# Weight rounding three units ahead at the end of each unit, with earlier column-sum copies, later gates and alternating attention row halves

## The edit

In the mixers and the dense mixer the preparation of a unit moves: ScalarE now rounds unit n + 3 as soon as unit n has been used, ahead of its work on the second tile of unit n, and VectorE makes the rest behind the tiles of unit n (in layer 1's units 0 to 4 ahead of the hooks, from unit 5 behind them). In layer 1 the column sums of a tile are copied as soon as the tile is done, those of unit 0 before the variance is known, and the last addition to the second tile comes behind the rounding. The gates of layer 1 run one unit later (TensorE after unit 2; ScalarE and VectorE in units 2 and 3). `unit_x` comes at the end of a unit instead of its head and, in the dense mixer's first chunk, in units 0, 2, 4 and 5. TensorE signals the first tile of unit 1 ahead of `mean_square_of(1)`, and it alternates the two 64-row halves in scores and states. SPLIT is 3 and AHEAD is 2.

```diff
                     pe.wait_ge(kd_read[l], 2)
-                    for par in range(2):
-                        r = slice(DK * par, DK * par + DK)
-                        for n, (t, h) in enumerate((t, h) for t in range(2) for h in range(par, HEADS, 2)):
-                            mm = pe.matmul(ps[4 + par][:, P * n:P * n + P], kg[r, h // 2, P * t:P * t + P],
-                                           proj[r, TQ + h // 2, P * t:P * t + P], start=True, stop=True)
-                        mm.then_inc(score_done[l], 1)
+                    for n, (t, pair) in enumerate((t, pair) for t in range(2) for pair in range(PAIRS)):
+                        for par in range(2):
+                            r = slice(DK * par, DK * par + DK)
+                            mm = pe.matmul(ps[4 + par][:, P * n:P * n + P], kg[r, pair, P * t:P * t + P],
+                                           proj[r, TQ + pair, P * t:P * t + P], start=True, stop=True)
+                            if n == 2 * PAIRS - 1:
+                                mm.then_inc(score_done[l], 1)
...
+                    for t in range(LAST // 2):
+                        for h in range(HEADS):
+                            for par in range(2):
+                                mm = head_state(2 * t + par, h, ps[6 + par], t * 256)
+                                if t == LAST // 2 - 1 and h == HEADS - 1:
+                                    mm.then_inc(ds_done[l], 1)
...
-                hooks = {1: gates, 5: turn_kv, 6: scores, 7: states, 8: outputs, 9: mean_squares}
...
                         split_product(ps[(2 * u + half) % 4][:, 0:wide], tiles[:KT // 2], True, False)
+                        mm = split_product(ps[(2 * u + half) % 4][:, 0:wide], tiles[KT // 2:], False, True)
+                        mm.then_inc(unit_used, 2) if half else mm.then_inc(tile_done, 1)
                         if l and u == 1 and half == 0:
                             mean_square_of(1)
-                        mm = split_product(ps[(2 * u + half) % 4][:, 0:wide], tiles[KT // 2:], False, True)
-                        mm.then_inc(unit_used, 2) if half else mm.then_inc(tile_done, 1)
                         if u == 1 and half == 0:
                             low_rank()
                     if u in hooks:
...
+            def read_columns(n):
+                act.activation(gbv[:, n % 4, :], ps[n % 4][:, T:W], ACT.Copy).then_inc(gb_read, 1)
...
                 def read_tile(n):
 
+                    act.activation(proj[:, proj_row(n), :], ps[n % 4][:, 0:T], ACT.Copy).then_inc(proj_ready[l], 1)
+
+                def add_column(n):
+
                     row = proj[:, proj_row(n), :]
-                    if l == 0:
-                        act.activation(row, ps[n % 4][:, 0:T], ACT.Copy).then_inc(proj_ready[l], 1)
-                        return
-                    act.activation(gbv[:, n % 4, :], ps[n % 4][:, T:W], ACT.Copy).then_inc(gb_read, 1)
                     act.wait_ge(gb_read, tile_at(n) - 8 * FC)
                     act.wait_ge(tile_shifted, tile_at(n))
                     act.activation(row, row, ACT.Identity, bias=gbv[:, n % 4, 1:2]).then_inc(proj_ready[l], 1)
...
+                else:
+                    hooks |= {1: [], 2: [z], 3: [softplus, exps, exp_rest]}
                 for u in range(12):
                     n = U_IN[l] + u
-                    if u < 11 and not (l and u == 0):
+                    if l:
+                        if 3 <= u < 3 + KT // 2:
+                            for k in range(2 * (u - 3), 2 * (u - 3) + 2):
+                                affine_x(1, k)
+                        if u:
+                            act.wait_ge(tile_done, TD_IN[l] + u + 1)
+                            read_columns(2 * u)
+                            add_column(2 * u)
+                            act.wait_ge(unit_used, 2 * (n + 1))
+                            read_columns(2 * u + 1)
+                            round_unit(n + SPLIT)
+                            add_column(2 * u + 1)
+                        else:
+                            add_column(0)
+                            add_column(1)
+                            low_rank()
+                        for hook in hooks.get(u, []):
+                            hook()
+                        continue
+                    if u < 11:
                         round_unit(n + AHEAD)
-                    if u == 1 and l == 0:
+                    if u == 1:
                         low_rank()
-                    if l and 2 <= u < 2 + KT // 2:
-                        for k in range(2 * (u - 2), 2 * (u - 2) + 2):
-                            affine_x(1, k)
                     for half in range(2):
                         if half:
                             act.wait_ge(unit_used, 2 * (n + 1))
                         else:
                             act.wait_ge(tile_done, TD_IN[l] + u + 1)
                         read_tile(2 * u + half)
-                    if u == 0 and l:
-                        low_rank()
                     if u == 11:
                         round_unit(n + AHEAD)
+                        round_unit(n + SPLIT)
                     for hook in hooks.get(u, []):
                         hook()
                 for u in range(UNITS_OUT):
-                    round_unit(U_OUT[l] + u + AHEAD)
                     for m in range(2 * u, 2 * u + 2):
+                        if m % 2 and u < UNITS_OUT - 1:
+                            round_unit(U_OUT[l] + u + SPLIT)
                         act.wait_ge(r_ready[l], m + 1)
...
             def dense_mixer():
                 def chunk(c, first=False, last=False):
                     for j in range(PER_CHUNK):
-                        if not (first and j == 0) and (not last or j < 5):
-                            round_unit(U_FFN + j + AHEAD, c, PER_CHUNK)
-                        if first and 1 <= j <= KT // 2:
-                            for k in range(2 * (j - 1), 2 * (j - 1) + 2):
+                        if first and j % 2:
+                            for k in range(j - 1, min(j + 1, KT)) if j < 5 else range(4, KT):
...
                         if j >= 4:
+                            if not last or j == 4:
+                                round_unit(U_FFN + j + SPLIT, c, PER_CHUNK)
                             continue
                         for half in range(2):
                             tile = 2 * j + half
+                            if half:
+                                round_unit(U_FFN + j + SPLIT, c, PER_CHUNK)
                             if j % 2 == 0:
...
-                for u in range(1, 1 + AHEAD):
-                    round_unit(U_IN[1] + u)
-                deviation(1, ps[7])
+                round_unit(U_IN[1] + AHEAD)
+
+                def first_tiles():
+                    act.wait_ge(unit_used, 2 * (U_IN[1] + 1))
+                    read_columns(0)
+                    read_columns(1)
+                    round_unit(U_IN[1] + SPLIT)
+
+                deviation(1, ps[7], first_tiles)
...
+                else:
+                    hooks |= {1: [], 2: [absolute], 3: [log_gates, gated_qk]}
                 for u in range(12):
-                    if u < 11 and not (l and u == 0):
-                        rest_unit(U_IN[l] + u + AHEAD)
-                    if l and 2 <= u < 2 + KT // 2:
-                        unit_x(1, 2 * (u - 2))
                     if l:
                         dve.wait_ge(tile_done, TD_IN[l] + u + 1)
                         scale_tile(2 * u)
@@ -1867,9 +1901,22 @@
                         scale_tile(2 * u + 1)
                         if u == 0:
                             scale_low_rank()
+                        if u < 5:
+                            rest_unit(U_IN[l] + u + SPLIT)
+                        for hook in hooks.get(u, []):
+                            hook()
+                        if u >= 5:
+                            rest_unit(U_IN[l] + u + SPLIT)
+                        if 2 <= u < 2 + KT // 2:
+                            unit_x(1, 2 * (u - 2))
+                        continue
+                    if u < 11:
+                        rest_unit(U_IN[l] + u + AHEAD)
                     for hook in hooks.get(u, []):
                         hook()
-                rest_unit(U_IN[l] + 11 + AHEAD)
+                if l == 0:
+                    rest_unit(U_IN[l] + 11 + AHEAD)
+                    rest_unit(U_IN[l] + 11 + SPLIT)
...
                 for u in range(UNITS_OUT):
                     n = U_OUT[l] + u
-                    rest_unit(n + AHEAD)
...
                             add_to_squares(2 * l, m - 1)
+                        if half and u < UNITS_OUT - 1:
+                            rest_unit(n + SPLIT)
...
                 def chunk(c, first=False, last=False):
                     for j in range(PER_CHUNK):
                         n, q = U_FFN + j, j // 2
-                        if not (first and j == 0) and (not last or j < 5):
```

(35 more changed lines are left out.)

## The program it belongs to

```python
for l in range(DEPTH):
    m, nb, ns = _mixer(x, conv_bufs[l], gla_states[l], w_in[l], w_alpha2[l], b_alpha[l],
                       conv_w[l], gla_norm_g[l], w_out[l])
    x = _layer_norm(ALPHA * x + m, ln_mix_g[l], ln_mix_b[l])
    if l % 2 == 0:
        f = _swiglu(x, ffn_w_gate[l // 2], ffn_w_up[l // 2], ffn_w_down[l // 2])
    else:
        f = _moe(x, moe_router[l // 2], moe_w_gate[l // 2], moe_w_up[l // 2], moe_w_down[l // 2])
    x = _layer_norm(ALPHA * x + f, ln_ffn_g[l], ln_ffn_b[l])

# in _mixer
proj = x @ w_in                       # conv gates, q, k, v, g and a low-rank part
y_conv = cb * short_conv(cc * ch)
log_a = log_sigmoid(a_lr @ w_alpha2 + b_alpha) / GATE_TEMP
o = gated linear attention of q, k, v with log_a, in chunks of 64 tokens
out = concat(y_conv, rms_norm(o) * silu(g)) @ w_out
```

## Baseline

| | before |
|---|---|
| median of 3 runs | 1626.39 us (1625.79 to 1626.8) |
| profiled execution | 1626.79 us |
| its span in the profile | 1625.2 us |
| TensorE matmul busy | 1569.6 us (97%) |
| VectorE busy | 1323.5 us (81%) |
| ScalarE busy | 1038.5 us (64%) |
| mean granted TensorE clock | 0.986 |

### Its profile

How to read it: one execution, slowest core, us unless ns; L and a number is a source line. 1 busy time by engine, 2 the same in 40 slices (tenths; PEclk the granted TensorE clock), 3 DMA queues, 4 the chain that set the end, 5 groups by cost and what they waited for, 6 DMA issues and landing times.

```text
span 1625.2 us, 23511 instructions
## 1 busy us (share of the span) xinstructions
PE 1569.6 (97%) x8443; PEld 1386.4 (85%) x8443; DVE 1323.5 (81%) x1585; ACT 1038.5 (64%) x1225; POOL 50.4 (3%) x81
## 2 busy tenths in 40 slices
PE   9999899999987889999999999999999999999997
PEld 8999899999977788888878888888888888888886
DVE  5577766666675678899989899989989889998997
ACT  4555433333344455787867887878878788787885
POOL 1003000000000001000200000000000000000100
PEclk9999999999998899999999999999999999999999
DMA  9526844444423314799999999999999999999992
GB/s 286 174 83 214 307 155 131 135 147 155 143 91 101 103 57 137 257 379 371 384 398 395 390 373 377 387 395 372 388 366 378 392 393 384 388 392 392 387 394 109
DMA packets 229906, 457.49 MB, mean 281 GB/s; under 512 B 10930, under 2 KB 73088, under 8 KB 229760
## 3 DMA queue, kind: packets, MB, share of 16 engines
q1 hardware_dynamic: 224288, 434.16, 73.9%
q0 software_dynamic: 5520, 22.04, 3.5%
HBM read 441.74 MB, written 17.58 MB: 283 GB/s over the span
## 4 chain that ended last, share of the span: by engine, by line
PE 71%; DVE 13%; ACT 7%; issue 6%; DMA 2%; SPq 0%; DVEq 0%; ACTq 0%
PE ps L1083 17%; PE ps L1058 12%; PE ps L1060 12%; PE ps L1059 12%; PE ps L684 5%; PE ps L686 5%; PE ps L685 5%; ACT whi L1182 4%; DVE wlo L1550 2%; DVE wlo L1555 2%; PE ps L1096 1%; DMA raw<-in_moe_w_down 1%; DVE hid L1929 1%; DVE hid L1936 1%; DVE hid L1926 1%
## 5 line engine op out<-in xcount | busy, mean ns | idle before, releaser
L1555 DVE TENSOR_TENSOR wlo<-raw,whi 128x1024 fp32r<-128x1024 f32 x672 | 779.6, 1220 | 49.9 <-ACT whi L1186 48.4
L1186 ACT ACTIVATE whi<-raw 128x1024 fp32r<-128x1024 f32 x672 | 675.1, 1055 | 70.7 <-PE ps L1083 42.1
L1058 PE MATMUL ps<-whi,xg 128*128 128x512 f32 x896 | 354.2, 395 | 3.3 <-DVE wlo L1555 3.3
L1060 PE MATMUL ps<-whi,xg 128*128 128x512 f32 x896 | 349.5, 390 | 0.0
L1059 PE MATMUL ps<-wlo,xg 128*128 128x512 f32 x896 | 349.0, 389 | 0.0
L684 PE MATMUL ps<-xh,whi 128*128 128x322 f32 (+1 forms) x832 | 264.0, 317 | 8.3 <-ACT proj L1278 7.0
L685 PE MATMUL ps<-xl,whi 128*128 128x322 f32 (+1 forms) x832 | 260.6, 313 | 0.0
L686 PE MATMUL ps<-xh,wlo 128*128 128x322 f32 (+1 forms) x832 | 260.5, 313 | 0.0
L1550 DVE TENSOR_TENSOR wlo<-raw,whi 128x2048 fp32r<-128x2048 f32 x73 | 167.2, 2291 | 107.0 <-ACT whi L1182 107.0
L1058 PEld LDWEIGHTS ps<-whi,xg 128*128 128x128 f32 x896 | 168.3, 188 | 38.0 <-DVE wlo L1555 2.8
L1060 PEld LDWEIGHTS ps<-whi,xg 128*128 128x128 f32 x896 | 168.2, 188 | 35.8
(11 more groups left out here) (376 smaller groups left out, 1512.7 us busy)
## 6 DMA issues: line engine op xcount, KB each, us to landing
raw<-in_moe_w_gate SPq DMA_DIRECT2D x112, 1024.0 KB, 8.4
raw<-in_moe_w_up SPq DMA_DIRECT2D x112, 1024.0 KB, 9.0
raw<-in_moe_w_down SPq DMA_DIRECT2D x112, 1024.0 KB, 8.3
raw<-in_w_in SPq DMA_DIRECT2D x23, 1024.0 KB, 5.5
raw<-in_ffn_w_gate SPq DMA_DIRECT2D x14, 1024.0 KB, 5.0
raw<-in_ffn_w_up SPq DMA_DIRECT2D x14, 1024.0 KB, 5.0
raw<-in_ffn_w_down SPq DMA_DIRECT2D x14, 1024.0 KB, 5.0
raw<-in_w_out SPq DMA_DIRECT2D x8, 1024.0 KB, 5.0
```

The costliest lines, as they stand in the source:

```text
L1058: pe.matmul(bank[:], xh_k, wh, start=k == 0, stop=False)
L1060: mm = pe.matmul(bank[:], xl_k, wh, start=False, stop=k == KT - 1)
L1186: act.activation(part(whi, n, SPLIT, h), part(raw, n, RAW, h), ACT.Copy).then_inc(hi_ready, 1)
L1555: dve.tensor_tensor(part(wlo, n, SPLIT, h), part(raw, n, RAW, h), part(whi, n, SPLIT, h).bitcast(F32), ALU.subtract).then_inc(lo_ready, 1)
```

## Timing with the edit

The kernel now needs 1.8% less time.

| | before | after |
|---|---|---|
| median | 1626.6 us (1625.79 to 1627.42) | 1596.96 us (1596.09 to 1598.73) |
| profiled execution | 1626.79 us | 1596.09 us |
| its span | 1625.2 us | 1594.6 us |
| mean granted TensorE clock | 0.986 | 0.992 |

The ratio is 0.9819, 95% interval 0.9802 to 0.9836: 29.6 us faster between the medians. The engines execute as many counted instructions as before (TensorE 8443, VectorE 1585, ScalarE 1225); TensorE's busy time is 14.9 us shorter all the same, at the higher mean clock. The pages before and then after show VectorE's rest (L1550, L1586) and ScalarE's rounding (L1182, L1189) for the mixers and the dense mixer. The last part of such a line is the idle time ahead of the group and what ended most of it.

The account below looks back on a forecast made before the run. The prediction took TensorE to set the pace of nearly the whole kernel, starving in layer 1's input projection. Gains of 16 + 7 + 1 = 24 us gave 1602 us, between 1589 and 1617.

Parts of the forecast that it names:

- Layer 1's mixer: Layer 1's input projection, where TensorE starves: 16 us gained, 12 from the loops and 4 from other changes and the clock.
- some 2 us in each of six loops: Layer 1's input projection: earlier rounding and column-sum copies out of VectorE's way shorten the ScalarE and VectorE loop, 12 us.
- the later gates, the early first sums and the clock: Layer 1: gates one unit later, first column sums copied early and a clock that falls less give 4 us together.
- Later gates as a gain: Layer 1: running the gates later was counted as one part of a 4 us gain, with no size of its own.
- Dense mixer: TensorE waits 10.2 us for `hl`, 5.3 in one wait; earlier rounding and `unit_x` leaving before `hl` give 7 us.
- `unit_x` leaving the unit ahead of `hl`: Dense mixer: `unit_x` no longer stands before `hl`, named beside the earlier rounding for the 7 us, without its own size.
- Row halves and the ends of the output projections: Alternating the row halves and the ends of the output projections may give 1 us.
- The way to a slower kernel: Rounding first delays ScalarE's additions and silu, banks come free 1.9 us later in a few units: about 1632 us, chance 0.05.
- The expert part: The change doesn't touch the experts, and TensorE goes on setting the pace there; no gain was counted.

## Afterwards

### Why the prediction came out right, and where its terms were off

The forecast was 1602 us, 24 us faster than before; the kernel got 29.6 us faster, inside the range of 1589 to 1617 us. **The main cause is the place of the rounding in ScalarE's order.** A unit of weights is rounded by ScalarE, and VectorE needs the rounded unit to make the rest. With the rounding alone moved back behind ScalarE's addition to the second tile of each unit in layer 1's input projection, the kernel took 1611.65 us, 14.5 us more than the changed one; with it alone moved back behind the work on the second tile in the dense mixer, 1609.13 us, 10.1 us more (both by the ratios to the kernel before, run next to each). That is 24.6 of the 29.4 us that the changed kernel's ratio stands for. In the traces layer 1's mixer takes 12.5 us more in the first, and the dense mixer 10.1 us more in the second, 22.6 of the 30.6 us between the spans. The engines execute as many instructions as before. Both runs take the rounding back out of the new order; the rounding moved by itself in the kernel before was not tried, nor was VectorE's rest, which moved along with it, put back alone.

- *Layer 1's mixer: 16 us forecast, 12 from some 2 us in each of six loops (units in which ScalarE and VectorE hand work to each other, the rounding and the rest one behind the other) and 4 from the later gates, the early first sums and the clock.* The sum held: from the first scaling to the end of the mixer the traces show 162.96 us before and 147.05 after, 15.9 us. The 12 us held too: with the rounding moved back this stretch took 12.5 us more, 1.7 to 1.9 us in each of units 1 to 5 and 1.3 and 1.2 in the next two. Of the 4 us, the early first sums with the rounding of unit 3 gave 2.2 (149.28 us with these put back) and the later gates nothing (147.21 with the gates put back); the clock's share wasn't tried, and 1 us is in none of these runs. That the sum came out to 0.1 us is partly luck. The mechanism was the one named: VectorE's wait for the rounding around this stretch fell from 21.7 to 3.7 us. Before, ScalarE rounded behind its addition to the second tile and, in the units of the gates, behind their steps; now it begins as VectorE starts to scale that tile.
- *Later gates as a gain.* They moved a wait and not the time. TensorE's wait ahead of the transposes of k is 5.1 us before and 9.5 after, and 5.7 with the gates put back, at nearly the same time of the kernel. What sets the time there is the loop of ScalarE and VectorE: its units 1 to 3 take 30.0 us on VectorE in the changed kernel and 29.1 with the gates put back, and the mixer as a whole the same to 0.2 us.
- *Dense mixer: 7 us forecast; this was the term that was mis-sized.* With the whole dense mixer put back the kernel lost 11.4 us, and the two traces show 10.8. The forecast took a part of TensorE's 10.2 us of waits for `hl`, the low part of the hidden layer. Nearly all of them went (0.9 us left), and with the long one went the slow stretch behind it. Before, TensorE stood still for 5.33 us in the first chunk, and its next matmuls started 0.27 us apart (0.15 in stretches with a granted clock of 1.00, the 2.4 GHz level); the granted clock from 184 to 189 us was 0.50, the 1.2 GHz level. The 23 matmuls up to 189.97 us took 6.2 us, where 0.15 us apart they would take 3.4: an estimate of 2.9 us that the forecast left out.

```profile
183.73 0.63 PE L684 MATMUL ps<-hh,whi 128*128 128x320 f32 x1 [5.33 <-DVE hl L1940]
184.16 0.47 PE L685 MATMUL ps<-hl,whi 128*128 128x320 f32 x1
184.43 0.47 PE L686 MATMUL ps<-hh,wlo 128*128 128x320 f32 x1
```

The stretch of 180 to 190 us before, and then after, as length, busy us of the five engines, granted clock, DMA share and GB/s: the mean granted clock was 0.66, and is 1.00 now.

```profile
180.00:190.00 10.00, 6.27 (x24) 6.27 (x25) 7.27 (x13) 3.94 (x5) 0.00 (x0) 0.66 0.78 269
```

```profile
180.00:190.00 10.00, 8.94 (x61) 8.68 (x60) 9.58 (x18) 4.74 (x6) 0.00 (x0) 1.00 0.99 339
```

- *`unit_x` leaving the unit ahead of `hl`, given as a second reason.* With the rounding ahead it hardly is one. With `unit_x` alone put back the kernel took 1598.12 us (ratio 0.981 against 0.9819) and the dense mixer 0.8 us more, though TensorE's wait for `hl` was 2.5 us instead of 0.9. In the old order of the rounding it was not tried.
- *Row halves and the ends of the output projections: 1 us.* Up to the first scaling of the dense mixer 2.3 us were gained. Of the row halves the trace shows that 16 score matmuls took 1.71 us before and 1.16 after, in layer 1; what they or the output projections give to the time was not tried by itself.
- *The way to a slower kernel, rounding ahead of the second tile holds up ScalarE's additions.* In one unit of layer 1 after the change VectorE is done with the second tile at 503.37 us and the addition begins at 503.89, behind the rounding, so it loses half a microsecond, and by the code TensorE needs the bank only a unit and a half on. The other order was the costly one.
- *The expert part, taken as unchanged,* was 1.6 us shorter in the profiled execution. Its code is the same in all the traces, the one before, the one after and the six with a part put back, and it took 983.3 to 986.4 us in them, so 1.6 us lies within that spread and is no effect that these runs show.

### What to carry to other kernels

When two in-order engines hand work to each other, put the step that the other engine will wait for (here the rounding, needed at once by VectorE) ahead of the step whose result has slack (here the addition, with a bank to spare); look for the engine with a short wait that comes back in every unit, here 11 waits of VectorE of up to 3.3 us. A long wait of TensorE is not by itself the cost of its stretch: it may be the place where a chain elsewhere is paid. Count behind a wait of TensorE also the matmuls that run at the lower clock. Where a run's total moves by a few us, read which stretch of its trace moved.

### What the runs showed of the hardware

Matmuls that alternate the two row halves ran closer together. The 16 score matmuls of layer 1, 64 rows each, before (one half after the other) and then after (alternating):

```profile
542.11 1.71 PE L816 MATMUL ps<-proj,kg 64*128 64x128 f32 x16
```

```profile
517.83 1.16 PE L816 MATMUL ps<-proj,kg 64*128 64x128 f32 x16
```

That is 0.55 us less for the same matmuls, whose mean duration in the profile is 285 ns in both; the granted clock was 1.00 in both places. Layer 0's 16 took 1.71 and 1.16 us too. The Trainium skill ("TensorE: Matmul & The Clock Gate", section "Part 3: Packing small matmuls — row/col tiling") says that small matmuls with different tile positions in the array can run concurrently in it; the trace agrees in kind, 1.71 us against 1.16, a gain of 1.5 times for two halves. The output bank alternates with the half, and no run here tells the two apart.
